# A decoder trunk on eight cores: the next head's projections between the steps of a linear-attention head, and a gate projected transposed

## What was changed

Heads have two buffers of qk, v and the samples' v. The qk and v projections of head 0 are made at the start; those of head h+1 are 288 matmuls, handed out four or eight at a time between the steps of head h's eight tiles, into two PSUM banks of their own. Before each head's tiles the gate is projected transposed (weights stationary, positions streaming) in twelve pieces between the preparing steps; ScalarE writes silu(g) straight into oT, and VectorE multiplies the transposed, normalized output into it. The norm's gain moves from GpSimd into the normalizing VectorE instruction. Two of the decay sums share a bank, O, u and su share two, each sample state's load stands right behind the store of the one before it in its buffer, and the weight loads are issued at other points.

```diff
...
+    fbank = {4: bank[4], 7: tbank[1].bitcast(F32)}
...
+    qk, vv = [], []
+    for i, (o_qk, o_vv) in enumerate(((R3 + 4352, R3 + 13568), (R3 + 21760, AC + 13920))):
+        qk.append(at("qk%d" % i, o_qk, (9, 512), BF16))
+        vv.append(at("vv%d" % i, o_vv, (8, 512), BF16))
+    vS = several("vS", R3 + 30976, 2, (512,), BF16)
...
+    def proj_bank(key, out):
+        B.put(key, (4, 7)[pn[0] % 2], pj, out)
+        pn[0] += 1
+        out.plan(key)
...
+            plan_one(("u", h, tb, 1), 2, rdd)
+            mm.plan(("inter", h, 2 * tb))
+            plan_one(("su", h, 2 * tb, 0), 3, rdd)
+            plan_one(("su", h, 2 * tb, 1), 2, rdd)
...
+        def proj_stream():
+
+            for h in range(4):
+                for kind in ("qk", "v"):
+                    ws = slot((kind, h))
+                    e.wait_ge(*ld_w[slot_of[(kind, h)]].at((kind, h)))
+                    for tb in range(9):
+                        T = rows(tb)
+                        key = (kind, h, tb)
+                        free(e, key)
+                        for kc in range(16):
+                            ins = e.matmul(fbank[B.of[key]][0:T, :], lhsT=hT[:, kc, tb * 128:tb * 128 + T], rhs=ws[:, kc, :],
+                                           start=(kc == 0), stop=(kc == 15))
+                            if kc == 15:
+                                ins.then_inc(pj.sem, 1)
+                            yield
+
+        stream = proj_stream()
+
+        def fill(n):
+            for _ in range(n):
+                next(stream)
+
+        def gate(h, i):
+            c, t = i // 3, i % 3
+            c0, n = TG[t]
+            ws = slot(("g", h))
+            if i == 0:
+                e.wait_ge(*ld_w[slot_of[("g", h)]].at(("g", h)))
+            key = ("g", h, c, t)
             free(e, key)
-            group(e, key, pbank[B.of[key]][0:T, :],
-                  [(hT[:, kc, tb * 128:tb * 128 + T], ws[:, kc, :]) for kc in range(16)])
+            for kc in range(16):
+                ins = e.matmul(fbank[B.of[key]][:, 0:n], lhsT=ws[:, kc, c * 128:(c + 1) * 128], rhs=hT[:, kc, c0:c0 + n],
+                               start=(kc == 0), stop=(kc == 15))
+            ins.then_inc(pj.sem, 1)
...
-            key = ("erb", h, tb)
-            free(e, key)
-            group(e, key, pbank[B.of[key]][0:T, 0:256], [(triu, gnla[0:T, :])])
             key = ("b", h, tb)
             free(e, key)
-            group(e, key, pbank[B.of[key]][0:T, 0:256], [(tri, gnla[0:T, :])])
+            bk = pbank[B.of[key]]
+            e.matmul(bk[0:T, 0:256], lhsT=tri, rhs=gnla[0:T, :], start=True, stop=True)
+            e.matmul(bk[0:T, 256:512], lhsT=triu, rhs=gnla[0:T, :], start=True, stop=True).then_inc(mm.sem, 1)
             key = ("dec", h, tb)
...
+        def upd(h, tb, dc):
+            key = ("u", h, tb, dc)
+            free(e, key)
+            group(e, key, pbank[B.of[key]], [(kt[tb % 2][:, dc * 128:(dc + 1) * 128], vv[h % 2][:, tb, :])])
+
+        def inter(h, s):
+            e.wait_ge(*s0_bf.at((h, s)))
+            for dc in range(2):
+                ins = e.matmul(bankOS[0:64, :], lhsT=QmT[:, dc, s, :], rhs=S0b[s % 2][:, dc, :], start=False,
+                               stop=(s == 15 and dc == 1))
+            ins.then_inc(mm.sem, 1)
+
+        def supd(h, s, dc):
+            key = ("su", h, s, dc)
+            free(e, key)
+            group(e, key, pbank[B.of[key]], [(Ktm[s % 2][0:64, dc * 128:(dc + 1) * 128], vS[h % 2][0:64, :])])
+
+        def head_start(h):
+            gate(h, 0)
+            gate(h, 1)
+            if h:
+                on_t(h - 1, 8, 0)
+            gate(h, 2)
+            gate(h, 3)
+            a1(h, 8)
+            gate(h, 4)
+            a2(h, 8)
+            gate(h, 5)
+            a1(h, 0)
+            gate(h, 6)
+            a4(h, 8)
+            gate(h, 7)
+            a2(h, 0)
+            gate(h, 8)
+            gate(h, 9)
+            a5(h, 8)
+            a4(h, 0)
+            gate(h, 10)
+            e.wait_ge(*rdd.at(("A", h, 8)))
+            e.wait_ge(*pja.at(("v", h, 8)))
+            free(e, ("OS", h))
+            e.matmul(bankOS[0:64, :], lhsT=ATS[0:64, 0:64], rhs=vS[h % 2][0:64, :], start=True, stop=False).then_inc(mm.sem, 1)
+            a5(h, 0)
+            gate(h, 11)
+
+        fill(288)
         for h in range(4):
-            for kind in ("qk", "v", "g"):
-                for tb in range(9):
-                    proj(kind, h, tb)
-            for tb in (8, 0):
-                a1(h, tb)
-                a2(h, tb)
-                a4(h, tb)
-                a5(h, tb)
-                if tb == 8:
-                    e.wait_ge(*os_cp.at(h))
-                    e.wait_ge(*rdd.at(("A", h, 8)))
-                    free(e, ("OS", h))
-                    e.matmul(bankOS[0:64, :], lhsT=ATS[0:64, 0:64], rhs=vS[0:64, :], start=True, stop=False).then_inc(mm.sem, 1)
+            nf = 4 if h < 3 else 0
+            head_start(h)
+            e.wait_ge(*qm_ok.at((h, 1)))
             for tb in range(8):
+                s = 2 * tb
                 if tb < 7:
                     a1(h, tb + 1)
+                fill(nf)
                 e.wait_ge(*rdd.at(("A", h, tb)))
-                e.wait_ge(*(rdd if tb % 2 else rda).at(("v", h, tb)))
+                e.wait_ge(*v_out(tb).at(("v", h, tb)))
                 e.wait_ge(*s_bf.at((h, tb)))
                 key = ("O", h, tb)
                 free(e, key)
-                group(e, key, pbank[3], [(AT[tb % 2], vv[:, tb, :])] +
+                group(e, key, pbank[3], [(AT[tb % 2], vv[h % 2][:, tb, :])] +
                       [(qkT[tb % 2][:, dc, :], Sbf[tb % 2][:, dc, :]) for dc in range(2)])
                 e.wait_ge(*kt_ok.at((h, tb, "t")))
-                for dc in range(2):
-                    key = ("u", h, tb, dc)
-                    free(e, key)
-                    group(e, key, pbank[B.of[key]], [(kt[tb % 2][:, dc * 128:(dc + 1) * 128], vv[:, tb, :])])
+                upd(h, tb, 0)
+                fill(nf)
                 if tb < 7:
                     a2(h, tb + 1)
-                for s in (2 * tb, 2 * tb + 1):
-                    e.wait_ge(*s0_bf.at((h, s)))
-                    e.wait_ge(*qm_ok.at((h, 1)))
-                    for dc in range(2):
-                        ins = e.matmul(bankOS[0:64, :], lhsT=QmT[:, dc, s, :], rhs=S0b[s % 2][:, dc, :], start=False,
-                                       stop=(s == 15 and dc == 1))
-                    ins.then_inc(mm.sem, 1)
-                    e.wait_ge(*ktm_ok.at((h, s)))
-                    for dc in range(2):
-                        key = ("su", h, s, dc)
-                        free(e, key)
-                        group(e, key, pbank[B.of[key]], [(Ktm[s % 2][0:64, dc * 128:(dc + 1) * 128], vS[0:64, :])])
+                upd(h, tb, 1)
+                fill(nf)
+                inter(h, s)
+                e.wait_ge(*ktm_ok.at((h, s)))
+                supd(h, s, 0)
+                fill(nf)
+                supd(h, s, 1)
+                fill(nf)
                 if tb < 7:
                     a4(h, tb + 1)
+                inter(h, s + 1)
+                e.wait_ge(*ktm_ok.at((h, s + 1)))
+                supd(h, s + 1, 0)
+                fill(nf)
                 on_t(h, tb, tb % 2)
+                fill(nf)
                 if tb < 7:
                     a5(h, tb + 1)
-            on_t(h, 8, 0)
+                supd(h, s + 1, 1)
+                fill(2 * nf)
+        on_t(3, 8, 0)
...
+        def gate(h, i):
+            c, t = i // 3, i % 3
+            c0, n = TG[t]
+            key = ("g", h, c, t)
+            e.wait_ge(*pj.at(key))
+            e.activation(out=oT[:, h * 4 + c, c0:c0 + n], in_=fbank[B.of[key]][:, 0:n], func=AF.Silu).then_inc(pja.sem, 1)
...
+        def ev(h, tb, p):
+
+            i = tb * 9 + p
+            if h < 3 and i % 4 == 3:
+                evac("qk" if i // 4 < 9 else "v", h + 1, i // 4 % 9)
...
             for tb in range(8):
+                s = 2 * tb
                 if tb < 7:
                     a1(h, tb + 1)
+                ev(h, tb, 0)
+                norm(h, tb)
+                ev(h, tb, 1)
+                cast_s0(h, s)
+                if tb < 7:
                     a2(h, tb + 1)
+                ev(h, tb, 2)
+                if tb < 7:
                     e.wait_ge(*rdd.at(("u", h, tb, 1)))
                     if tb:
                         e.wait_ge(*mm.at(("O", h, tb - 1)))
                     elif h:
                         e.wait_ge(*mm.at(("O", h - 1, 7)))
                     e.activation(out=Sbf[(tb + 1) % 2], in_=S_all[:, h], func=AF.Copy).then_inc(s_bf.sem, 1)
-                norm(h, tb)
-                for s in (2 * tb, 2 * tb + 1):
-                    i = h * 16 + s
-                    e.wait_ge(*s0_ld[s % 2].at((h, s)))
-                    if i >= 2:
-                        e.wait_ge(*mm.at(("inter", (i - 2) // 16, (i - 2) % 16)))
```

(260 more changed lines are left out.)

74 lines of the change are left out of this document (30 added, 44 removed).

## The program it belongs to

```python
h = rmsnorm(x, g_norm1)
z = h @ w_in
q, k, v, g, a_lr, ... = jnp.split(z, split_idx, axis=-1)
log_a = log_sigmoid(a_lr @ w_a2 + b_a) / 16
# per chunk, per head: b = cumsum(log_a)
q_dec, k_inv, k_tail = q * exp(b), k * exp(-b), k * exp(b_last - b)
o = where(causal, q_dec @ k_inv.T, 0) @ v + q_dec @ S
S = exp(b_last)[:, None] * S + k_tail.T @ v
o = rmsnorm(o, g_gla_norm)
o = o * silu(g)
y_a = o @ w_o_gla
```

## Baseline

| | |
|---|---|
| time, median of 3 | 3786.61 us (lowest 3783.65) |
| profiled execution, its own time | 3785.56 us |
| span of its slowest core | 3784.0 us (all cores 3753.1 to 3784.0) |
| PE busy | 3186.0 us, 84% of the span |
| VectorE, ScalarE, GpSimd busy | 1202.1, 728.7, 200.9 us |
| chain that ended last | PE 79%, DMA 7%, ScalarE 6%, issue 4%, VectorE 2% |
| mean granted clock of the slowest core | 0.884 |

### Its profile

One profiled execution on the slowest core, in us unless ns is written; L12 is line 12 of the kernel. 1 busy time (PEld: TensorE's weight loads), 2 busy tenths in 40 slices (PEclk: granted clock), 3 DMA queues, 4 the chain that ended last, 5 costly groups with the idle time before them and its releaser, 6 DMA issues.

```text
span 3784.0 us, 47668 instructions; the slowest of 8 cores (3753.1 to 3784.0 us)
## 1 busy us (share of the span) xinstructions
PE 3186.0 (84%) x17460; PEld 1539.9 (41%) x17460; DVE 1202.1 (32%) x1929; ACT 728.7 (19%) x1462; POOL 200.9 (5%) x197
## 2 busy tenths in 40 slices
PE   3777597696786875799998889998889999999996
PEld 1444343242332332344444344443444444444442
DVE  3122412304214123222221231212235544455447
ACT  3111413313223133011111442010130011000112
POOL 0000002011011011000000000000000000000000
PEclk9888586595785865899999999999989999999998
DMA  6222613514433416513131234447414444443344
GB/s 145 34 34 34 145 39 79 150 27 113 119 54 121 91 56 139 94 31 53 31 51 31 45 64 71 67 67 172 65 25 71 71 74 77 68 67 67 68 67 128
DMA packets 217712, 284.41 MB, mean 75 GB/s; under 512 B 6816, under 2 KB 170272, under 8 KB 212529
## 3 DMA queue, kind: packets, MB, share of 16 engines
q0 software_dynamic: 167376, 163.65, 28.7%
q1 hardware_dynamic: 50111, 117.70, 9.3%
HBM read 399.64 MB, written 48.74 MB: 118 GB/s over the span
## 4 chain that ended last, share of the span: by engine, by line
PE 79%; DMA 7%; ACT 6%; issue 4%; DVE 2%; SPq 0%; DVEq 0%; ACTq 0%; POOLq 0%
PE bank L605 74%; DMA wslot<-w_in 2%; PE bankOS L817 2%; DMA wslot<-w_out 1%; DMA S<-sg_in 1%; DMA p_x<-x_pre 1%; ACT S0b L1149 1%; DMA sg_s<-S 1%; DMA m_x<-x_main 1%; ACT junk L1095 1%; DMA sct<-sc_in 1%; PE tbank L760 0%; ACT f_junk L958 0%; PE tbank L634 0%; PE bank L858 0%
## 5 line engine op out<-in xcount | busy, mean ns | idle before, releaser
L605 PE MATMUL bank<-wslot,fT 128*128 128x512 bf16 (+1 forms) x2304 | 501.3, 379 | 0.0
L605 PE MATMUL bank<-hfT,wslot 128*128 128x512 bf16 (+1 forms) x3072 | 476.0, 318 | 0.8 <-ACT hfT L983 0.8
L605 PE MATMUL bank<-hT,wslot 128*128 128x512 bf16 (+1 forms) x2560 | 469.9, 344 | 2.3 <-SPq L1712 2.3
L1593 DVE TENSOR_TENSOR x<-bank,x 128x512 f32<-128x512 f32 (+1 forms) x576 | 397.1, 691 | 100.3 <-DVE x L1593 73.1
L605 PE MATMUL bank<-wslot,hT 128*128 128x512 bf16 (+1 forms) x1728 | 383.2, 384 | 0.9 <-DVEq L1712 0.9
L605 PEld LDWEIGHTS bank<-wslot,fT 128*128 128x128 bf16 (+1 forms) x2304 | 226.0, 99 | 271.7 <-issue 10.1
L605 PEld LDWEIGHTS bank<-hfT,wslot 128*128 128x128 bf16 x3072 | 231.3, 98 | 247.6 <-issue 7.5
L605 PEld LDWEIGHTS bank<-hT,wslot 128*128 128x128 bf16 x2560 | 218.1, 99 | 242.4 <-issue 9.7
L605 PEld LDWEIGHTS bank<-wslot,hT 128*128 128x128 bf16 (+1 forms) x1728 | 171.2, 100 | 211.3 <-issue 18.9
L1242 ACT ACTIVATE xs<-bank 128x512 f32<-128x512 f32 (+1 forms) x192 | 84.0, 471 | 829.8 <-PE bank L605 829.7
L605 PE MATMUL bank<-wslot,hpT 128*128 128x512 bf16 (+1 forms) x1024 | 176.9, 334 | 53.2 <-DMA wslot<-w_in 52.1
(11 more groups left out here) (194 smaller groups left out, 2555.9 us busy)
## 6 DMA issues: line engine op xcount, KB each, us to landing
wslot<-w_ff POOLq DMA_DIRECT2D x32, 2048.0 KB, 14.7
wslot<-w_in POOLq DMA_DIRECT2D x20, 2048.0 KB, 14.2
S<-sg_in SPq DMA_DIRECT2D x64, 512.0 KB, 4.2
sg_s<-S SPq DMA_DIRECT2D x64, 512.0 KB, 3.0
wslot<-w_in POOLq DMA_DIRECT2D x28, 1024.0 KB, 13.3
p_x<-x_pre SPq DMA_DIRECT2D x8, 1024.0 KB, 8.0
m_x<-x_main SPq DMA_DIRECT2D x8, 1024.0 KB, 5.0
wslot<-w_o_gla POOLq DMA_DIRECT2D x4, 2048.0 KB, 14.4
```

The lines of the kernel that those rows point to most:

```text
L605: ins = e.matmul(out, lhsT=l, rhs=r, start=(i == 0), stop=(i == n - 1))
L1593: e.tensor_tensor(out=x1[tb][0:T, cg * 512:(cg + 1) * 512], in0=pbank[B.of[key]][0:T, :], in1=x1[tb][0:T, cg * 512:(cg + 1) * 512], op=ALU ...
```

## On the chip

Change in run time: -7.6%.

The changed kernel takes 3498 us: the ratio to the kernel before is 0.9244, with an interval of 0.9217 to 0.927, so it is 7.6% faster, about 287 us.

What follows compares the result with a forecast made beforehand. The prediction took the chain of small steps between engines to bound the core. Attention: 64 + 4 x (43 + 124) + 12 + 30 = 774 us, 239 us less, so the kernel takes 3548 us, range 3470 to 3645.

Steps and rivals of the forecast that it cites:

- the chain of steps: In the linear attention core: small steps between engines, not any one engine, bound a tile at 16.7 us.
- 13.7 us of TensorE: In a filled tile: TensorE's total work, projections plus the tile's own, 13.7 us.
- 8.0 us of projections: In a filled tile: 36 projection matmuls at 0.223 us each cost 8.0 us.
- 5.7 us of own TensorE work: In a tile: its own TensorE work at full clock, about half of 11.4 us, 5.7 us.
- 1.8 us for waits: In a filled tile: waits left beyond 13.7 us of TensorE, giving an estimated 15.5 us a tile.
- the sum had 774: Whole linear attention after the change: all terms added to 774 us, 239 us less than before.
- Head 0's block: At the attention's start: head 0's qk and v projections, 64 us.
- each head start: Before each head's tiles: 144 gate matmuls, about 33 us, plus some 10 us of preparing steps, 43 us.
- colliding loads: In mid-core: weight loads now meeting the sample states' loads cost 30 us.
- the last head: Last head's tiles: with nothing to fill in, still put at 15.5 us a tile.
- 12 us of stores: At the attention's end: the last stores, 12 us.
- The strongest way to slower: In the core: clock stays 0.50, tile costs 27.5 us, kernel near 3836 us; slower by over 2% had chance 0.03.

## Afterwards

### Why the prediction was right, and what it left out

The kernel became 287 us faster, from 3786 to 3498 us; forecast were 239 us, with a range that holds the result. Taken apart by runs on the chip, the gain has three parts:

| | projections in a block | projections between the steps |
|---|---|---|
| steps of a tile in the old order | 3692 us (with the old banks and order of the states' loads) | 3648 us |
| steps of a tile in the new order | 3631 us | 3498 us |

The kernel before stands at 3786 us. **The main cause is that the projections of three heads went into the waits of the tiles, and that the steps were reordered so that the tiles could take them**: the two together brought 3692 to 3498, 194 us. The filling alone brought 44 us, the order alone 61 us, and 89 us came only when both were there. These three figures are not clean, for the run with both undone also has the old PSUM banks and the old order of the states' loads. Its tile took 16.75 us; an unfilled tile of the old order with the banks that leave room for the filling took 18.1 us, for there TensorE waited for VectorE to free a shared bank, 9.6 us a head, a wait that the old banks do not show. With the new banks the run with both undone would take some 38 us longer (4 x 9.6, an estimate); the filling alone would then be worth about 82 us, the order alone 99, and 51 would come only with both. The other 94 us are the rest of the change: with order and filling both undone, a head still fell from 251.8 to 230.9 us, 12.5 us of it ahead of the first tile, where the gate's projection now stands between the preparing steps, and 8.4 us at the end, where the weight load has moved away from the states' loads and the samples' output is finished later. That these are the causes is read from the traces; no run put one of them back alone.

**What bounds the core.** It was said that the chain of steps bounds a tile (16.7 us, with 11.4 of TensorE at clock 0.50), and that waits are there to be filled. That was right for the new order of the steps: with it and no filling a head's eight tiles took 110 us, with 288 matmuls more 130 us, so 64 us of projections cost 20. The 13.7 us of TensorE that the forecast put in a tile came out too: 14.1 us, at full clock, in a head with the weight loads thinned.

**What the forecast left out: the order of the steps.** The forecast added 8.0 us of projections to 5.7 us of own TensorE work, put 1.8 us for waits, and did not speak of the order of the steps. Nothing in this sum depends on the order, so it would have given 15.5 us a tile for the old one too; with the projections filled into the old order a tile took 21.5 us in the mean, for TensorE waited up to 4.1 us per tile for ScalarE's cast of a sample state, as long as without the filling. That the change reordered the steps as well made the sum come out, and in this the forecast was lucky. ScalarE works in order, and its next instruction was an exponential of sums that TensorE made only after the filled matmuls; norm and casts stood behind it though their inputs were there. Filling ahead of that step delayed it. The Trainium skill says on the page "PSUM — Partial Sum Buffer", section "Engine vs sequencer instructions", that ScalarE's and VectorE's queues are strictly first in, first out; this trace agrees, with ScalarE idle for 4.11 us, in 3.6 of which the output it was to normalize lay finished. Moving norm and first cast ahead on ScalarE alone brought 66 us of the 150 that separate the orders; moving only that cast back in the changed kernel cost 66 us. The rest of the 150 was not taken apart by a run; in the trace, with ScalarE's order mended, TensorE waited 16.0 us per head for VectorE's normalizing instruction, up to 2.2 us at a time. Of the 122 us by which the filled tiles of the two orders differ, TensorE's waits are 79 us (120 against 41); in the other 43 us it was busy longer with the same matmuls (395 against 352 us), at a granted clock of 0.86 to 0.89 against 0.92 to 0.95.

**The sizes.** The attention took 736.8 us where the sum had 774. Head 0's block was 62.7 us (64 forecast), each head start 40 to 42 (43). The filled tiles took 393.6 us in all (24 x 15.5 + 30 for colliding loads made 402): 14.2 us undisturbed and 16.4 in the mean. The collisions were sized well: with eight weight loads of three heads cut to a sixteenth the filled tiles took 363.0 us, 30.6 less, and the kernel 35 us less. The mis-sized term was the last head: it was put at 15.5 us a tile and 12 us of stores, 136 us, as a tile that the change hardly touches; it took 117.8, since the new order makes an unfilled tile of about 13 us (12.4 to 13.9), bounded by the round of a sample state (store, load, cast, product, update). That is 18 of the 37 us by which the attention was over-estimated; the head starts are 9, the filled tiles 8. Another 10 us of the gain lie outside the attention, and their cause stays open; the two profiles are of different cores.

**The other side.** The strongest way to slower was a clock that stays at 0.50 in the tiles. It did not come: filled tiles ran at 0.92 to 0.95 of 2.4 GHz in the mean, and even in the old order, with TensorE's waits, at 0.86 to 0.89, where unfilled ones had 0.52 to 0.64. The Trainium skill's page "TensorE: Matmul & The Clock Gate", section "What's actually happening", has the throttled clock as the default, which activity releases; the trace agrees, with 0.62 in the unfilled and 0.93 in the filled tiles of the new order (second head). What threatened was a longer chain: its waits cost most, and the clock that fell with them the rest.

### What to carry to other kernels

Before filling independent matmuls into a chain, list for each in-order engine what stands ahead of the instruction that TensorE will wait for; whatever needs a later step of TensorE must stand behind it, or the filling lengthens the chain. Work that is ready goes first in each list: here one cast, moved past a few instructions on ScalarE, was worth 66 us of 3500. And test a filling and a reordering as two by two, with all else equal, since part of the gain comes only with both: here 89 us as measured, about 51 by the estimate above.

### What the runs showed of the hardware that was not expected

The gate's Silu between the exponentials makes ScalarE load its function tables ten times in the last head's start of 41.7 us. The timeline of the changed kernel there:

```profile
1089.24 0.60 ACT L1192 ACTIVATE oT<-bank 128x512 bf16<-128x512 f32 x1
1089.85 1.28 ACT L1142 ACT_TABLE_LOAD   x1
1091.15 0.38 ACT L1142 ACTIVATE geb<-bank 64x256 f32<-64x256 f32 x1
...
1092.29 0.84 PE L613 MATMUL bank<-w_a2b,alr 17*128 17x256 f32 x2 [2.30 <-ACT decS L1155]
```

A switch costs 1.28 us and begins and ends without a gap, 12.8 us in all. TensorE waited for ScalarE behind such switches only twice, 2.30 us in the head start and 1.70 us just after it, for ScalarE has slack while gates are projected: it was busy for 24.66 of the 41.7 us. The Trainium skill's page "ScalarE: Activation LUTs", section "What ACT_TABLE_LOAD costs", gives the same 1283 ns and adds 1380 ns of draining for every switch; here no such drain shows, the load starts 0.01 us after the activation before it, so the measurement decides.

The other surprise is how far a weight load slows the small transfers. In the changed kernel's chain of waits, start, length and what, a sample state's store and load in the first head, with a weight load issued at 677.46, and later ones:

```profile
677.48 5.83 DMA sg_s<-S
683.37 12.57 DMA S<-sg_in
696.07 1.06 ACT S0b L1205
...
718.78 4.27 DMA sg_s<-S
723.11 3.72 DMA S<-sg_in
```

The same 512 KB took 12.57 us and 3.72 us. With the weight loads cut to a sixteenth, no such load in the chain of the filled tiles took more than 5.15 us.
